# Modulation rows of the retention stage: six single products, or three pairs side by side a tile later

## The chip, the cores and the metric

One core of one Trainium2 chip runs the whole kernel. The metric is the device time of the program in microseconds, the median over several runs. Engines are named as in the profile: PE is TensorE (its matmuls), PEld its weight loads, DVE VectorE, ACT ScalarE, POOL GpSimd, SP the engine that only issues DMAs.

## What is computed

One layer of a hybrid backbone over 640 tokens of width 1024 (128 context tokens, 512 latent tokens), in float32. A mixing sub-layer (short convolution beside four heads of retention) is followed by a mixture of 32 experts. Both sub-layers are modulated by rows that depend on a conditioning vector:

```python
def modulation(cvec, w, b, dtype):
    h = jax.nn.silu(cvec.astype(jnp.float32)) @ w.astype(jnp.float32) + b.astype(jnp.float32)
    h = h.reshape(cvec.shape[0], 1, 6 * D_MODEL).astype(dtype)
    return jnp.split(h, 6, axis=-1)

def block(x, mod, s_f0, s_b0, is_grid, p):
    ...
    sh1, sc1, g1, sh2, sc2, g2 = mod
    xn = rmsnorm(x, norm_mix_g) * (1 + sc1) + sh1
    m, s_f, s_b = mixer(xn, w_in, conv_w, w_out, a_fwd, a_bwd, s_f0, s_b0, is_grid)
    x = x + g1 * m
    xn = rmsnorm(x, norm_ffn_g) * (1 + sc2) + sh2
    x = x + g2 * hier_moe(xn, w_rg, b_rg, w_re, b_re, w1, w3, w2)
    return x, s_f, s_b
```

There are two conditioning vectors (context and latent), so each of the six modulations is two rows of 1024. The retention normalises its output per head and gates it; the output projection, the gated residual, the router and the experts come after.

## The kernel before, in words

The six modulations are cut into twelve slices of 512 columns. Slices 0 to 3 are needed at the very start. Slices 4 to 9 (first gate, second shift, second scale, two slices each) are made in the retention stage, one or two per token tile (`MOD_TURNS`), and slices 10 and 11 (second gate, `LATE_MODS`) at its end.

One slice is made in two steps. `mod_slice` multiplies the two conditioning vectors (padded to 32 columns) with the 2 MB weight slice: eight products into four strips of 32 PSUM partitions of bank 6 (L1094), two products for each strip. ACT copies these partial sums to the SBUF tile `modsum` (L957, partitions 0 to 97). Then `mod_row` on PE (L1258) sums the four strips by a product with a 0/1 table of two columns, which also picks the bias row that lies in the six partitions below the sums (98 to 103). The result is two partitions of bank 7, which ACT copies to `modrow` (L971). POOL writes each pair of slices to HBM (`mod_rows_out`, L711) and reads it back spread over all partitions (`rows_back`, L719). The late slices have sums, bias and rows of their own (`late_mod` L1268, L961; `late_mod_row` L1279, L965), their rows made inside the output projection.

The order of each engine is written out by hand. For tile t, PE makes the transposes of the next tile's queries and keys (L1231, L1233), the output products of tile t (L1295 to L1298), a state update (L1189), the sums of a slice (L1094), the scores of the next tile (L1245), the row of that slice (L1258), and the transposes of the normalised output (L1314); in tile 0 a second slice and its row follow. `modsum` and bank 7 are single buffers, so ACT overwrites `modsum` only when the row before it is made, and PE makes a row only when ACT has copied the row before. The wait of `mod_row`:

```python
pe.wait_ge(mod_ev, s + 1)
if s > ADA_FIRST:
    pe.wait_ge(modrow_ev, s - ADA_FIRST)
```

Beside this DVE normalises tile t (L1801, L1802, L1805 and two products, at whose end PE may transpose: `yr_ready`), updates the forward state, and masks the scores of the next tile (`masked`, `sm_ready`), all in one order. ACT copies, squares and takes roots. SP loads the weights: each slice into a place of the ring when the slice that lay there has been used. After the stage PE projects the output (`project`, L1346, and in three split products L1135 to L1137 from tile 1 on); the late rows stand behind the first half tile. DVE multiplies with the first gate and adds the residual (L1618), then normalises with the second scale and shift. Then come the router, the sort of tokens to experts, and the stream of expert weights, 3 MB for each of 32 experts.

Of the kernel before, what the change touches and what calls it, by code (L numbers as in the profile page):

```python
# [18 lines left out]
SL = 512  # L19
# [12 lines left out]
ADA_FIRST = 4  # L32
ADA_ALL = 12
# [8 lines left out]
MOD_TURNS = ((4, 5), (6,), (7,), (8,), (9,))  # L42
LATE_MODS = (10, 11)
DVE_SUMS = (1, 3)
ROW_MODS = (4, 5, 6, 7, 8, 9)

SUM_ROWS = 98
BIASED_ROWS = SUM_ROWS + len(ROW_MODS)

# [24 lines left out]
ACT = mybir.ActivationFunctionType  # L74
# [58 lines left out]
def layer(nc, a, y_prompt, y_sample, new_f, new_b):  # L133
# [3 lines left out]
    mod_rows = nc.dram_tensor("mod_rows", (4, 2, D), F32, kind="Internal").ap()  # L137
# [4 lines left out]
    with ExitStack() as ctx:  # L142
# [70 lines left out]
        def k(name):  # L213
            lo, hi = CONSTS[name]
            return kept[:, lo:hi]
# [292 lines left out]
        def _(sp):  # L508
# [7 lines left out]
            sp.dma_start(x[:, 3:5, :], latent[:, 2:4, :]).then_inc(x_in[2], 16)  # L516
            sp.dma_start(modsum[SUM_ROWS:BIASED_ROWS, :],
                         a["b_ada"].rearrange("a (s n) -> (a s) n", n=SL)[ROW_MODS[0]:ROW_MODS[-1] + 1, :]).then_inc(b_ada_in, 16)

# [36 lines left out]
            for c in range(3):  # L556
                sp.wait_ge(mod_out[c], 16)
                sp.wait_ge(rows_in[c], 32 if c == 3 else 16)
# [10 lines left out]
            sp.wait_ge(yT_mm, NT)  # L569
            sp.wait_ge(modrow_ev, len(ROW_MODS))  # L570
            for n in (0, 1, 2, 4):
# [101 lines left out]
        def _(pool):  # L673
# [35 lines left out]
            def mod_rows_out(c):  # L709
                pool.wait_ge(modrow_ev, 2 * c + 2)  # L710
                pool.dma_start(mod_rows[c].rearrange("s (h n) -> s h n", h=2), modrow[32 * c:32 * c + 2, :, :]).then_inc(mod_out[c], 16)  # L711

# [12 lines left out]
            pool.wait_ge(o_mm, NT)  # L725
            pool.wait_ge(mod_out[0], 16)
            rows_back(0)
# [3 lines left out]
            pool.dma_start(g_ffn, a["norm_ffn_g"].partition_broadcast(P)).then_inc(gffn_in, 16)  # L731
            pool.wait_ge(mod_out[2], 16)
            rows_back(2)
            pool.wait_ge(mod_out[1], 16)
            rows_back(1)
# [22 lines left out]
            y_low(2)  # L758
            pool.wait_ge(mod_out[3], 16)
            rows_back(3)  # L760
# [55 lines left out]
        def _(act):  # L816
# [135 lines left out]
            def mod_sum(s):  # L952
                n = s - ADA_FIRST
                act.wait_ge(mod_mm, s + 1)
                if n >= 1:
                    act.wait_ge(modrow_mm, n)
                act.activation(modsum[0:SUM_ROWS, :], bank[6][0:SUM_ROWS, :], ACT.Copy).then_inc(mod_ev, 1)  # L957

# [4 lines left out]
            def late_mod_row(n):  # L963
                act.wait_ge(modrow_mm, LATE_MODS[n] - ADA_FIRST + 1)
                act.activation(late_row[96:98, n, :], bank[7 - n][96:98, :], ACT.Copy).then_inc(modrow_ev, 1)  # L965

            def mod_row(s):
                n = s - ADA_FIRST
                c = n // 2
                act.wait_ge(modrow_mm, n + 1)  # L970
                act.activation(modrow[32 * c:32 * c + 2, n % 2, :], bank[7][32 * c:32 * c + 2, :], ACT.Copy).then_inc(modrow_ev, 1)  # L971

            keys_T(0)
            for t in range(NT):
                if t + 1 < NT:
                    keys_T(t + 1)
                act.wait_ge(o_mm, t + 1)
                act.activation(q[:, t, :], bank[3][:, :], ACT.Square).then_inc(osq_done, 1)
                act.wait_ge(oms_done, t + 1)
                act.activation(hstat[:, 1, :], hstat[:, 0, :], ACT.Sqrt).then_inc(oroot_done, 1)  # L980
                mod_sum(MOD_TURNS[t][0])
                if t >= 1:
                    mod_row(MOD_TURNS[t - 1][-1])
                act.wait_ge(yT_mm, t + 1)
                act.activation(yretT[:, t, :, :], bank[5][:, :].rearrange("p (m t) -> p m t", m=CB),
                               ACT.Copy).then_inc(yT_ev, 1)
                if len(MOD_TURNS[t]) > 1:
                    mod_row(MOD_TURNS[t][0])
                    mod_sum(MOD_TURNS[t][1])
            late_mod_sum(0)  # L990
            mod_row(MOD_TURNS[-1][-1])

# [8 lines left out]
            def y_high(t):  # L1001

                if t == 1:
                    act.wait_ge(modrow_mm, ADA_ALL - ADA_FIRST)
# [11 lines left out]
            late_mod_row(1)  # L1016
            act.wait_ge(modrow_ev, ADA_ALL - ADA_FIRST)
            act.dma_start(mod_rows[3].rearrange("s (h n) -> s h n", h=2), late_row[96:98, :, :]).then_inc(mod_out[3], 16)
            y_high(1)
# [67 lines left out]
        def _(pe):  # L1087
# [160 lines left out]

            def mod_row(s):

                c = (s - ADA_FIRST) // 2
                pe.wait_ge(mod_ev, s + 1)
                if s > ADA_FIRST:
                    pe.wait_ge(modrow_ev, s - ADA_FIRST)
                if s == ADA_FIRST:
                    pe.wait_ge(b_ada_in, 16)
                at = 2 * ROW_MODS.index(s)
                pe.matmul(bank[7][32 * c:32 * c + 2, :], k("sel_rows")[0:BIASED_ROWS, at:at + 2], modsum[0:BIASED_ROWS, :],  # L1258
                          start=True, stop=True).then_inc(modrow_mm, 1)

# [11 lines left out]
            def late_mod_row(n):  # L1272

                pe.wait_ge(mod_ev, LATE_MODS[n] + 1)
                if n == 0:
                    pe.wait_ge(modrow_ev, len(ROW_MODS))
                    pe.wait_ge(mod_ev, LATE_MODS[0])
                    pe.wait_ge(b_late_in, 16 * 2)
                pe.matmul(bank[7 - n][96:98, :], k("sel_rows")[0:SUM_ROWS + 1, 0:2], late_sum[n][0:SUM_ROWS + 1, :],  # L1279
                          start=True, stop=True).then_inc(modrow_mm, 1)  # L1280
# [3 lines left out]
            for t in range(NT):  # L1284
# [222 lines left out]

            pe.wait_ge(modrow_ev, ADA_ALL - ADA_FIRST)

# [717 lines left out]
```

## Time and profile before

| | us |
|---|---|
| Median of 3 runs | 670.75 |
| Lowest and highest run | 669.83 and 670.93 |
| Span of the profiled execution | 664.1 |
| Median less span | 6.65 |

The profiled execution is given by its span, from its first to its last instruction; it has no device time of its own. Share of the span that an engine was busy: PE 91%, PEld 65%, DVE 47%, ACT 23%, POOL 23%. The chain of work that ended last is 73% PE and 17% DMA. Mean granted clock of TensorE: 0.974 of full speed.

How to read it: from 0 to 250 us lie the input norm and projection, from 250 to 296 the retention stage proper, from 296 to some 366 the output projection with norm and router, then the sort, and from 400 on the experts.

### The profile page before, as it was taken

Reading aid. Unit: us, or ns where it says so; the run is one execution under the profiler, and the core shown is the slowest. Engines: PE = TensorE matmul, PEld = TensorE weight load, DVE = VectorE, ACT = ScalarE, POOL = GpSimd, SP = SyncE. Lnnn points to the kernel's source line nnn. Section 1 sums busy time; section 2 is a strip of 40 time slices with the busy share of each in tenths; the row PEclk is TensorE's granted clock in tenths of the full one; section 3 lists DMA queues with packets and bytes.
Section 4 is the critical chain, followed back from the end, with each engine's and each line's share of the span. In section 5 each row is a group of like instructions: output and inputs, shape, how many; then the busy total and the mean of one; then the engine's idle time right before and its main releaser. Section 6 shows DMA issues by size and latency. Waiting matters only on the chain.

```text
span 664.1 us, 8989 instructions
## 1 busy us (share of the span) xinstructions
PE 605.6 (91%) x3680; PEld 430.1 (65%) x3680; DVE 312.5 (47%) x634; ACT 153.9 (23%) x297; POOL 151.4 (23%) x121
## 2 busy tenths in 40 slices
PE   3799999999999989999999799999998778887786
PEld 3479999988888875743788696555554444444342
DVE  1433118806150426636866854544544645354316
ACT  5335522113223224346221111110110000000014
POOL 0041733324333200012520102122122111111110
PEclk9989999999999999999989889999999988899998
DMA  7985340311303069878761989999999999999967
GB/s 274 386 299 209 85 159 1 127 54 74 127 0 127 23 233 389 304 270 311 281 220 63 390 314 386 414 419 418 419 417 418 419 419 419 418 418 418 410 261 280
DMA packets 50379, 183.81 MB, mean 277 GB/s; under 512 B 5860, under 2 KB 6036, under 8 KB 38944
## 3 DMA queue, kind: packets, MB, share of 16 engines
q1 hardware_dynamic: 42156, 161.59, 62.4%
q0 software_dynamic: 7216, 18.99, 8.0%
q10 hardware_dynamic: 964, 2.63, 1.1%
q8 instruction: 30, 0.49, 0.3%
q14 instruction: 13, 0.11, 0.1%
HBM read 172.79 MB, written 16.81 MB: 285 GB/s over the span
## 4 chain that ended last, share of the span: by engine, by line
PE 73%; DMA 17%; DVE 4%; SPq 3%; ACT 2%; issue 1%; DVEq 0%; ACTq 0%
PE bank L1135 12%; PE bank L1136 12%; PE bank L1137 12%; PE bank L1484 10%; DMA ring<-in_w_up_e 8%; DMA arena_ab<-in_w_up_e 4%; DMA x<-in_w_up_e 4%; PE bank L1504 4%; PE bank L1346 3%; PE bank L1094 3%; PE bank L1581 2%; PE bank L1429 2%; PE bank L1111 2%; SPq L521 1%; PE bank L1476 1%; PE bank L1189 1%
## 5 line engine op out<-in xcount | busy, mean ns | idle before, releaser
L1484 PE MATMUL bank<-ring,arena_ab 128*64 128x256 f32 x352 | 81.7, 386 | 13.9 <-DMA ring<-in_w_up_e 13.5
L682 POOL TENSOR_TENSOR w_lo<-ring,w_hi 128x1024 fp32r<-128x1024 f32 x25 | 61.3, 2452 | 112.6 <-ACT w_hi L861 112.6
L1488 PE MATMUL bank<-ring,arena_ab 128*64 128x256 f32 x352 | 81.7, 386 | 0.0
L1484 PEld LDWEIGHTS bank<-ring,arena_ab 128*64 128x64 f32 x352 | 48.0, 139 | 50.3 <-DMA ring<-in_w_up_e 22.3
L1618 DVE TENSOR_TENSOR arena_ab<-arena_ab,bank 64x256 f32<-64x256 f32 x32 | 19.5, 610 | 113.7 <-ACT arena_ab L1042 113.7
L1135 PE MATMUL bank<-arena_ab_r,w_hi 128*128 128x320 f32 x192 | 62.1, 324 | 3.0 <-DVE xn_lo L1618 2.9
L1135 PE MATMUL bank<-w_hi,arena_ab_r 128*128 128x512 f32 x160 | 63.3, 396 | 0.0
L1136 PE MATMUL bank<-w_lo,arena_ab_r 128*128 128x512 f32 x160 | 62.9, 393 | 0.0
L1137 PE MATMUL bank<-w_hi,xn_lo 128*128 128x512 f32 x160 | 62.8, 392 | 0.0
L783 POOL DMA_INDIRECT expert_out_rows<-arena_ab,row_out x32 | 32.0, 1001 | 132.6 <-DVE arena_ab L1618 132.6
L1136 PE MATMUL bank<-xn_lo,w_hi 128*128 128x320 f32 x192 | 59.9, 312 | 0.0
L1137 PE MATMUL bank<-arena_ab_r,w_lo 128*128 128x320 f32 x192 | 59.8, 311 | 0.0
L1042 ACT ACTIVATE arena_ab<-bank 64x256 f32<-64x256 f32 x32 | 12.0, 375 | 205.4 <-PE bank L1488 205.4
L861 ACT ACTIVATE w_hi<-ring 128x1024 fp32r<-128x1024 f32 x25 | 26.5, 1061 | 114.1 <-PE bank L1137 114.1
L1488 PEld LDWEIGHTS bank<-ring,arena_ab 128*64 128x64 f32 x352 | 48.0, 139 | 0.0
L1504 PE MATMUL bank<-ring,arena_ab 128*64 128x512 f32 x176 | 42.6, 605 | 0.9 <-ACT arena_ab L1046 0.9
L1135 PEld LDWEIGHTS bank<-arena_ab_r,w_hi 128*128 128x128 f32 x192 | 36.9, 192 | 6.1 <-issue 5.0
L1137 PEld LDWEIGHTS bank<-arena_ab_r,w_lo 128*128 128x128 f32 x192 | 37.0, 193 | 0.0
L1136 PEld LDWEIGHTS bank<-xn_lo,w_hi 128*128 128x128 f32 x192 | 37.0, 192 | 0.0
L1137 PEld LDWEIGHTS bank<-w_hi,xn_lo 128*128 128x128 f32 x160 | 30.0, 188 | 7.2
L1136 PEld LDWEIGHTS bank<-w_lo,arena_ab_r 128*128 128x128 f32 x160 | 30.0, 188 | 6.7
L1135 PEld LDWEIGHTS bank<-w_hi,arena_ab_r 128*128 128x128 f32 x160 | 30.1, 188 | 6.6
(288 smaller groups left out, 1089.3 us busy)
## 6 DMA issues: line engine op xcount, KB each, us to landing
ring<-in_w_ada SPq DMA_DIRECT2D x11, 2048.0 KB, 12.1
ring<-in_w_down_e SPq DMA_DIRECT2D x22, 1024.0 KB, 25.6
ring<-in_w_gate_e SPq DMA_DIRECT2D x22, 1024.0 KB, 23.1
ring<-in_w_up_e SPq DMA_DIRECT2D x22, 1024.0 KB, 26.4
ring<-in_w_in SPq DMA_DIRECT2D x6, 2048.0 KB, 8.5
arena_ab<-in_w_down_e SPq DMA_DIRECT2D x15, 512.0 KB, 24.7
x<-in_w_gate_e SPq DMA_DIRECT2D x5, 1024.0 KB, 24.8
arena_ab<-in_w_gate_e SPq DMA_DIRECT2D x5, 1024.0 KB, 24.1
```

The lines of the kernel that those rows point to most:

```text
L682: pool.tensor_tensor(as_piece(w_lo[p_ % 2], p_), piece_of(w, p_), as_piece(w_hi[p_ % 2], p_), ALU.subtract).then_inc(w_lo_ready, 1)
L783: pool.indirect_dma_start(half_rows, bass.IndirectOffsetOnAxis(ap=column, axis=0), ysb[:, p_, :], None, bounds_check=2 * 2 * TOK - 1, oob_ ...
L861: act.activation(as_piece(w_hi[piece % 2], piece), piece_of(w, piece), ACT.Copy).then_inc(w_hi_ready, 1)
L1094: last = pe.matmul(out[32 * j:32 * j + 32, :], cs[:, kt, :], w[:, kt, :], start=(kt < 4), stop=(kt >= 4))
L1135: pe.matmul(out, lhs[0], rhs[0], start=start, stop=False)
L1136: pe.matmul(out, lhs[0], rhs[1], start=False, stop=False)
L1137: return pe.matmul(out, lhs[1], rhs[0], start=False, stop=stop)
L1346: last = pe.matmul(bank[n % 4][:, :], lhs, w[:, kt, :], start=(kt == 0), stop=(kt == KT - 1))
L1484: pe.matmul(bank[2 + p_][0:BLK, 0:DE], lhs, w_gate(s)[:, kt, :], start=(kt == 0), stop=(kt == KT - 1))
L1488: last = pe.matmul(bank[2 + p_][BLK:2 * BLK, 0:DE], lhs, w_up(s)[:, kt, :], start=(kt == 0), stop=(kt == KT - 1))
L1504: last = pe.matmul(bank[6 + p_][BLK * half:BLK * half + BLK, :], hidT[:, p_, c, :], w_down(s, c)[:, SL * half:SL * half + SL], start=(c == ...
L1618: return dve.tensor_tensor(out, in0, in1, op)
```

## The change

The rows of slices 4 to 9 are made in three pairs. The sums of even slices go to `modsum` and those of odd slices to a second tile, `b_ada_all` (free in this stage), which now gets the bias rows too, by a second small DMA. `mod_row_pair(c)` makes the rows of slices 4+2c and 5+2c with two products in two neighbouring strips of bank 7 (partitions 0 and 32, or 64 and 96). Pair 0 stands in tile 1, pair 1 in tile 3, each where the single row stood, and pair 2 behind the sums of the last late slice. ACT copies a pair in one instruction of 34 partitions. POOL and ACT write each pair to HBM with two DMAs in the place of one. The two late rows, formerly both in partitions 96 and 97, are now in 96 (bank 7) and 64 (bank 6).

```diff
 LATE_MODS = (10, 11)
+LATE_AT = (96, 64)
...
+ROW_TURNS = {1: 0, 3: 1}
...
-            sp.dma_start(modsum[SUM_ROWS:BIASED_ROWS, :],
-                         a["b_ada"].rearrange("a (s n) -> (a s) n", n=SL)[ROW_MODS[0]:ROW_MODS[-1] + 1, :]).then_inc(b_ada_in, 16)
+            for rows_ in (modsum, b_ada_all):
+                sp.dma_start(rows_[SUM_ROWS:BIASED_ROWS, :],
+                             a["b_ada"].rearrange("a (s n) -> (a s) n", n=SL)[ROW_MODS[0]:ROW_MODS[-1] + 1, :]).then_inc(b_ada_in, 16)
...
             def mod_rows_out(c):
-                pool.wait_ge(modrow_ev, 2 * c + 2)
-                pool.dma_start(mod_rows[c].rearrange("s (h n) -> s h n", h=2), modrow[32 * c:32 * c + 2, :, :]).then_inc(mod_out[c], 16)
+                pool.wait_ge(modrow_ev, c + 1)
+                for half in range(2):
+                    lo = 64 * (c % 2) + 32 * half
+                    pool.dma_start(mod_rows[c][:, SL * half:SL * half + SL], modrow[lo:lo + 2, c // 2, :]).then_inc(mod_out[c], 16)
...
             def mod_sum(s):
-                n = s - ADA_FIRST
                 act.wait_ge(mod_mm, s + 1)
-                if n >= 1:
-                    act.wait_ge(modrow_mm, n)
-                act.activation(modsum[0:SUM_ROWS, :], bank[6][0:SUM_ROWS, :], ACT.Copy).then_inc(mod_ev, 1)
+                if s >= ADA_FIRST + 2:
+                    act.wait_ge(modrow_mm, (s - ADA_FIRST) // 2)
+                act.activation((modsum, b_ada_all)[s % 2][0:SUM_ROWS, :], bank[6][0:SUM_ROWS, :], ACT.Copy).then_inc(mod_ev, 1)
...
+            def mod_row_pair(c):
+                act.wait_ge(modrow_mm, c + 1)
+                part_ = slice(64 * (c % 2), 64 * (c % 2) + 34)
+                act.activation(modrow[part_, c // 2, :], bank[7][part_, :], ACT.Copy).then_inc(modrow_ev, 1)
...
                 mod_sum(MOD_TURNS[t][0])
-                if t >= 1:
-                    mod_row(MOD_TURNS[t - 1][-1])
                 act.wait_ge(yT_mm, t + 1)
                 act.activation(yretT[:, t, :, :], bank[5][:, :].rearrange("p (m t) -> p m t", m=CB),
                                ACT.Copy).then_inc(yT_ev, 1)
+                if t in ROW_TURNS:
+                    mod_row_pair(ROW_TURNS[t])
                 if len(MOD_TURNS[t]) > 1:
-                    mod_row(MOD_TURNS[t][0])
                     mod_sum(MOD_TURNS[t][1])
             late_mod_sum(0)
-            mod_row(MOD_TURNS[-1][-1])
+            mod_row_pair(2)
...
+            def mod_row_pair(c):
+
+                pe.wait_ge(mod_ev, ADA_FIRST + 2 * c + 2)
+                if c == 0:
+                    pe.wait_ge(b_ada_in, 16 * 2)
+                elif c == 2:
+                    pe.wait_ge(modrow_ev, 1)
+                for half, sums in enumerate((modsum, b_ada_all)):
+                    to = 64 * (c % 2) + 32 * half
+                    at = 2 * (2 * c + half)
+                    last = pe.matmul(bank[7][to:to + 2, :], k("sel_rows")[0:BIASED_ROWS, at:at + 2], sums[0:BIASED_ROWS, :],
+                                     start=True, stop=True)
+                last.then_inc(modrow_mm, 1)
...
-                pe.matmul(bank[7 - n][96:98, :], k("sel_rows")[0:SUM_ROWS + 1, 0:2], late_sum[n][0:SUM_ROWS + 1, :],
+                pe.matmul(bank[7 - n][LATE_AT[n]:LATE_AT[n] + 2, :], k("sel_rows")[0:SUM_ROWS + 1, 0:2], late_sum[n][0:SUM_ROWS + 1, :],
                           start=True, stop=True).then_inc(modrow_mm, 1)
...
                 s = MOD_TURNS[t][0]
+                pe.wait_ge(mod_ev, s)
                 mod_slice(s, N_IN + s, bank[6])
...
-                mod_row(s)
+                if t in ROW_TURNS:
+                    mod_row_pair(ROW_TURNS[t])
                 pe.wait_ge(yr_ready, t + 1)
...
                 for s in MOD_TURNS[t][1:]:
+                    pe.wait_ge(mod_ev, s)
                     mod_slice(s, N_IN + s, bank[6])
-                    mod_row(s)
             late_mod(1)
+            mod_row_pair(2)
             pe.wait_ge(yT_ev, NT)
-            pe.wait_ge(modrow_ev, LATE_MODS[0] - ADA_FIRST)
+            pe.wait_ge(modrow_ev, 3)
```

How PE's order changes in tile 0 (L1258 is the row; bank 5 takes the output's transposes, bank 0 those of the next queries). Before:

```order
L1094 MATMUL bank6<-ring,cs 32x512 x8
L1245 MATMUL bank2<-arena_cd 128x128 x4
L1258 MATMUL bank7<-modsum,kept 2x512
L1314 MATMUL bank5<-kept,arena_ab 128x128 x4
L1094 MATMUL bank6<-ring,cs 32x512 x8
L1258 MATMUL bank7<-modsum,kept 2x512
L1231 MATMUL bank0<-kept,arena_ab 128x128 x4
```

With the change (the row is now L1264):

```order
L1099 MATMUL bank6<-ring,cs 32x512 x8
L1250 MATMUL bank2<-arena_cd 128x128 x4
L1323 MATMUL bank5<-kept,arena_ab 128x128 x4
L1099 MATMUL bank6<-ring,cs 32x512 x8
L1236 MATMUL bank0<-kept,arena_ab 128x128 x4
```

Both rows have left tile 0. The pair stands in tile 1, between the scores and the transposes, and reads two tiles:

```order
L1250 MATMUL bank2<-arena_cd 128x128 x4
L1264 MATMUL bank7<-modsum,kept 2x512
L1264 MATMUL bank7<-b_ada_rows,kept 2x512
L1323 MATMUL bank5<-kept,arena_ab 128x128 x4
```

Tiles 0, 2 and 4 have no row ahead of their transposes any more. PE's order at the end of the stage, before:

```order
L1094 MATMUL bank6<-ring,cs 32x512 x8
L1268 MATMUL bank2<-ring,cs 32x512 x8
L1258 MATMUL bank7<-modsum,kept 2x512
L1314 MATMUL bank5<-kept,arena_ab 128x128 x4
L1268 MATMUL bank3<-ring,cs 32x512 x8
L1346 MATMUL bank0<-ring,arena_cd 128x512 x4
```

With the change:

```order
L1099 MATMUL bank6<-ring,cs 32x512 x8
L1275 MATMUL bank2<-ring,cs 32x512 x8
L1323 MATMUL bank5<-kept,arena_ab 128x128 x4
L1275 MATMUL bank3<-ring,cs 32x512 x8
L1264 MATMUL bank7<-modsum,kept 2x512
L1264 MATMUL bank7<-b_ada_rows,kept 2x512
L1356 MATMUL bank0<-ring,arena_cd 128x512 x4
```

The last pair has moved behind the late sums and stands directly ahead of the output projection.

## Rows read from the trace of the kernel before

**Rows 1.** The page's first line: span of the profiled execution, number of its instructions.

```profile
span 664.1 us, 8989 instructions
```

**Rows 2.** Windows: stretch, its length, busy us (count) of PE, PEld, DVE, ACT, POOL; clock; DMA; GB/s.

```profile
250.00:296.00 46.00, 44.44 (x336) 26.43 (x336) 26.26 (x49) 17.31 (x32) 1.09 (x2) 1.00 0.87 317
```

**Rows 3.** Timeline of PE, tile 0 (start us, busy us, engine, line, operation, count).

```profile
252.86 1.02 PE L1258 MATMUL bank<-modsum,kept 104*2 104x512 f32 x2
253.81 0.66 PE L1314 MATMUL bank<-kept,arena_ab 128*128 128x128 f32 x4
254.40 1.92 PE L1094 MATMUL bank<-ring,cs 128*32 128x512 f32 x16
257.04 1.02 PE L1258 MATMUL bank<-modsum,kept 104*2 104x512 f32 x2 [0.72 <-ACT modsum L957]
257.99 0.66 PE L1231 MATMUL bank<-kept,arena_ab 128*128 128x128 f32 x4
```

**Rows 4.** Timeline of PE, tiles 1 and 2.

```profile
264.60 1.16 PE L1245 MATMUL bank<-arena_cd 128*128 128x128 f32 x8
...
266.90 0.65 PE L1314 MATMUL bank<-kept,arena_ab 128*128 128x128 f32 x4
...
273.94 1.16 PE L1245 MATMUL bank<-arena_cd 128*128 128x128 f32 x8
275.43 1.02 PE L1258 MATMUL bank<-modsum,kept 104*2 104x512 f32 x2 [0.33 <-ACT ring L971]
276.38 0.66 PE L1314 MATMUL bank<-kept,arena_ab 128*128 128x128 f32 x4
...
277.75 0.39 PE L1295 MATMUL bank<-arena_ab,arena_cd 128*128 128x128 f32 x2
```

**Rows 5.** Timeline of PE, tile 4 and the end of the stage.

```profile
290.88 1.90 PE L1268 MATMUL bank<-ring,cs 128*32 128x512 f32 x16
292.61 1.02 PE L1258 MATMUL bank<-modsum,kept 104*2 104x512 f32 x2
...
296.05 2.38 PE L1346 MATMUL bank<-ring,arena_cd 128*128 128x512 f32 x5
```

**Rows 6.** Timeline of DVE in the same stretch.

```profile
252.45 0.69 DVE L1618 TENSOR_TENSOR arena_ab<-arena_ab,hstat 128x512 f32<-128x512 f32 x1
...
275.55 0.69 DVE L1618 TENSOR_TENSOR arena_cd<-bank,ring 128x512 f32<-128x512 f32 x1
...
291.60 0.69 DVE L1618 TENSOR_TENSOR arena_ab<-arena_ab,hstat 128x512 f32<-128x512 f32 x1
```

**Rows 7.** Timeline of ACT: the last row evacuation of the stage.

```profile
295.36 0.59 ACT L971 ACTIVATE ring<-bank 2x512 f32<-2x512 f32 x1
```

**Rows 8.** Timeline of PE: the two late rows, one after the other.

```profile
303.08 1.88 PE L1279 MATMUL bank<-arena_ab,kept 99*2 99x512 f32 x4
```

**Rows 9.** Timeline of DVE, output projection of tiles 0 and 1.

```profile
312.06 0.69 DVE L1618 TENSOR_TENSOR arena_cd<-bank,arena_ab 128x512 f32<-128x512 f32 x1 [0.54 <-PE bank L1346]
...
318.93 0.69 DVE L1618 TENSOR_TENSOR arena_cd<-bank,arena_ab 128x512 f32<-128x512 f32 x1 [0.52 <-PE bank L1346]
```

**Rows 10.** Timeline of POOL after the stage.

```profile
297.32 1.00 POOL L729 DMA_DIRECT2D arena_ab<-in_b_ada  x2
```

**Rows 11.** DMA issues, 165 to 345 us (tiles, queue, count, KB, median us to landing).

```profile
ring<-in_w_out SPq DMA_DIRECT2D x2, 2048.0 KB, 8.0
arena_ab<-mod_rows POOLq DMA_DIRECT2D x3, 1024.0 KB, 7.7
arena_ab<-in_b_ada POOLq DMA_DIRECT2D x2, 2.0 KB, 4.4
```

**Rows 12.** Timeline of SP: the load of the biases at the start.

```profile
3.58 1.00 SPq L517 DMA_DIRECT2D modsum<-in_b_ada  x1
```

**Rows 13.** Windows: a stretch at the lower clock, and one of the experts.

```profile
344.00:346.00 2.00, 2.00 (x7) 1.52 (x6) 1.86 (x6) 0.00 (x0) 0.54 (x1) 0.50 0.93 365
475.00:480.00 5.00, 5.00 (x38) 2.71 (x36) 2.38 (x4) 0.65 (x2) 0.99 (x1) 1.00 1.02 415
```

More of the change, by code:

```diff
@@ L556, in _ @@
             for c in range(3):
-                sp.wait_ge(mod_out[c], 16)
+                sp.wait_ge(mod_out[c], 32)
                 sp.wait_ge(rows_in[c], 32 if c == 3 else 16)
@@ L569, in _ @@
             sp.wait_ge(yT_mm, NT)
-            sp.wait_ge(modrow_ev, len(ROW_MODS))
+            sp.wait_ge(modrow_ev, 3)
             for n in (0, 1, 2, 4):
@@ L725, in _ @@
             pool.wait_ge(o_mm, NT)
-            pool.wait_ge(mod_out[0], 16)
+            pool.wait_ge(mod_out[0], 32)
             rows_back(0)
@@ L731, in _ @@
             pool.dma_start(g_ffn, a["norm_ffn_g"].partition_broadcast(P)).then_inc(gffn_in, 16)
-            pool.wait_ge(mod_out[2], 16)
+            pool.wait_ge(mod_out[2], 32)
             rows_back(2)
-            pool.wait_ge(mod_out[1], 16)
+            pool.wait_ge(mod_out[1], 32)
             rows_back(1)
@@ L758, in _ @@
             y_low(2)
-            pool.wait_ge(mod_out[3], 16)
+            pool.wait_ge(mod_out[3], 32)
             rows_back(3)
@@ L963, in late_mod_row @@
             def late_mod_row(n):
[L964 to L971, printed above, removed]
+                act.wait_ge(modrow_mm, 3 + n + 1)
+                act.activation(late_row[LATE_AT[n]:LATE_AT[n] + 2, n, :], bank[7 - n][LATE_AT[n]:LATE_AT[n] + 2, :],
+                               ACT.Copy).then_inc(modrow_ev, 1)
+            def mod_row_pair(c):
+                act.wait_ge(modrow_mm, c + 1)
+                part_ = slice(64 * (c % 2), 64 * (c % 2) + 34)
+                act.activation(modrow[part_, c // 2, :], bank[7][part_, :], ACT.Copy).then_inc(modrow_ev, 1)
             keys_T(0)
@@ L1003, in y_high @@
                 if t == 1:
-                    act.wait_ge(modrow_mm, ADA_ALL - ADA_FIRST)
+                    act.wait_ge(modrow_mm, 5)
                 elif t == 2:
@@ L1016, in _ @@
             late_mod_row(1)
-            act.wait_ge(modrow_ev, ADA_ALL - ADA_FIRST)
-            act.dma_start(mod_rows[3].rearrange("s (h n) -> s h n", h=2), late_row[96:98, :, :]).then_inc(mod_out[3], 16)
+            act.wait_ge(modrow_ev, 5)
+            for half in range(2):
+                act.dma_start(mod_rows[3][:, SL * half:SL * half + SL], late_row[LATE_AT[half]:LATE_AT[half] + 2, half, :]
+                              ).then_inc(mod_out[3], 16)
             y_high(1)
@@ L1247, in scores @@
                 last.then_inc(sc_mm, 1)
[L1249 to L1259, printed above, removed]
+            def mod_row_pair(c):
[10 more added lines that the diff above has]
+                last.then_inc(modrow_mm, 1)
             def late_mod(n):
@@ L1275, in late_mod_row @@
                 if n == 0:
-                    pe.wait_ge(modrow_ev, len(ROW_MODS))
-                    pe.wait_ge(mod_ev, LATE_MODS[0])
+                    pe.wait_ge(modrow_ev, 3)
+                    pe.wait_ge(mod_ev, ADA_ALL)
                     pe.wait_ge(b_late_in, 16 * 2)
-                pe.matmul(bank[7 - n][96:98, :], k("sel_rows")[0:SUM_ROWS + 1, 0:2], late_sum[n][0:SUM_ROWS + 1, :],
+                pe.matmul(bank[7 - n][LATE_AT[n]:LATE_AT[n] + 2, :], k("sel_rows")[0:SUM_ROWS + 1, 0:2], late_sum[n][0:SUM_ROWS + 1, :],
                           start=True, stop=True).then_inc(modrow_mm, 1)
@@ L1316, in _ @@
                 for s in MOD_TURNS[t][1:]:
+                    pe.wait_ge(mod_ev, s)
                     mod_slice(s, N_IN + s, bank[6])
-                    mod_row(s)
             late_mod(1)
+            mod_row_pair(2)
             pe.wait_ge(yT_ev, NT)
-            pe.wait_ge(modrow_ev, LATE_MODS[0] - ADA_FIRST)
+            pe.wait_ge(modrow_ev, 3)
             def project(t, half, steps=range(KT)):
@@ L1506, in down @@
                 last.then_inc(down_mm, 1)
-            pe.wait_ge(modrow_ev, ADA_ALL - ADA_FIRST)
+            pe.wait_ge(modrow_ev, 5)
             def finish(n):
```

## The prediction

> **What bounds the kernel now.** I read the page's first line, then the windows, then the timelines of PE, DVE, ACT and POOL around the stage, and last the DMA issues. The profiled span is 664.1 us [rows 1] and the median of the runs 670.75, 6.65 more; I make the sum against the span and take it off the median. Within the retention stage PE is busy 44.4 of 46 us, DVE 26, ACT 17 [rows 2]: PE's own order sets the pace, and what leaves that order is time, as long as no other engine becomes late. The weight loads use the DMA engines at 0.87 there, so I ask below whether they stay early.
>
> **What a row costs.** A row product takes two records of PE and 1.02 us to its end; the next instruction starts 0.95 us after it (252.86 to 253.81) [rows 3]. On top come waits. In tile 0 PE finishes the second slice's sums, waits 0.72 us for ACT's copy, then makes the row, and only at 257.99 goes on to the next queries [rows 3]. In tiles 2 and 3 it waits 0.33 us for ACT to empty bank 7 [rows 4].
>
> **Tile 0: gain 2.3.** With both rows gone, the transposes (253.81 before) wait only for DVE's product, which ends at 252.45 + 0.69 = 253.14 [rows 6], say 253.2. They take 0.59 (253.81 to 254.40), the second sums 1.9, so the next queries start at 255.7 in the place of 257.99 [rows 3]. The new wait for ACT's copy of slice 4 costs nothing: the row before waited for the same copy and ran at 252.86.
>
> **Tiles 1 to 3: gain 0.2, 1.3, 0.3.** Tile 1 takes 2.30 us from the scores to the transposes (264.60 to 266.90) [rows 4]. Scores cost 1.16: 273.94 to 275.43 less the 0.33 of waiting [rows 4]. With a pair of cost d the way is 1.16 + d. What is d? No row shows this pair. Nearest are the sums: sixteen records of L1094 take 1.92 us while two records of a row take 1.02 [rows 3]; so four strips work at once, and a pair needs two strips. From below a pair costs what one row costs, 0.95; from above, two rows in turn, 1.9. I take 0.95, since the sums have the same 512 columns and the same strips. Then tile 1 saves 2.30 − 2.11 = 0.2. Tile 2 has no row: 2.44 (273.94 to 276.38) less 1.16 is 1.3 [rows 4]. Tile 3 repeats tile 2's pattern but keeps a pair: 2.44 − 2.11 = 0.3. What would be late next is DVE in tile 2: it masks the scores at 275.55 + 0.69 = 276.24, and the output products that need them started at 277.75 [rows 4, 6]. Shifted by 1.3 they start at 276.5, so 0.2 us is left and PE stays the bound. The transposes in tile 2 also stay behind DVE's product, which is earlier still.
>
> Here a rule would say more. The row shows 1.16 for eight records of scores that follow strip work. The Trainium skill (TensorEngine Tiling (Array Packing), Key Properties) says that a change of the tiling mode drains the array; by it tiles 0, 2 and 4 lose two changes each, and their gain is a few tenths larger. This case's spacing is in keeping with it, but does not isolate it. By the rule the whole sum would be about 4.4 in the place of 4.2; DVE's mask lets only 0.2 of it through in tile 2.
>
> **The end of the stage: loss 0.75.** Before, from the row at 292.61 to the projection at 296.05 were 3.44 us: the row 0.95, transposes and late sums 2.49 [rows 5]. The transposes stay unbound: DVE's product ends at 291.60 + 0.69 = 292.29, ahead of 292.61 [rows 5, 6]. ACT's last copy of a row ran beside the late sums (295.36 to 295.95) [rows 7]. Now the pair follows those sums and the projection waits until ACT has copied it (`modrow_ev`, 3): 2.49 + 1.02 for the pair to its end + 0.6 for the copy + some 0.1 for the two handovers = 4.2. A wait that was covered is now open; queued behind it is the whole projection.
>
> **The late rows: gain 0.85.** Four records of L1279 take 1.88 us: both rows lie in the same strip [rows 8]. In two strips they cost what one does, 1.02. The gain is 0 at worst, 0.86 at best; I take the best by the argument for d. DVE is near here: it had 0.54 us of idle before residual 0, second half, and again 0.52 before the next [rows 9], so it falls 0.3 behind and catches up.
>
> **ACT** loses six copies of 0.6 and gains three, and has one more DMA to issue (0.5); it is busy 17 of 46 us [rows 2]. In tiles 1 and 3 the copy of the new sums waits for the pair. Nothing waits for that copy before the next tile's sums, several us later. Cost 0.
>
> **Queues.** SP has one more bias load at the start, 1.00 us of issue ahead of the first weights [rows 12]. Bounds 0 and 1.0. I take 0: the input (640 x 1024 x 4 bytes, 2.6 MB, some 6.3 us at the 415 GB/s of rows 13) is queued by then and keeps the DMA engines fed. POOL issues three more DMAs; two of its small ones take 1.00 us [rows 10], so 0.5 each. Two fall beside PE's work in tiles 1 and 3; the third stands ahead of the bias loads for the late rows. Before, the second of these was issued at 297.8 and landed 4.4 us on, at 302.2; PE wanted it at 303.08, 0.9 to spare [rows 8, 10, 11]. Now POOL has 0.5 more ahead of it and starts, as before, with the copy that also lets the projection go, so some 0.4 is left. Cost 0, but the cover is thin. The output weights land 8.0 us after issue [rows 11]; the first issue hangs on the sums of slice 8. Those of slice 7 end at 273.94, and a tile takes 9.5 us (266.90 to 276.38) [rows 4]: 283.4 + 8.0 = 291.4, 4.6 ahead of the projection at 296.05 [rows 5], and both ends move with PE. SP's other loads hang on PE as well.
>
> **Sum.** 2.3 + 0.2 + 1.3 + 0.3 − 0.75 + 0.85 = 4.2 us. Behind the stage PE's chain leads through projection, norm and router to the release of the expert places, so the stream of expert weights starts as much earlier, and ends so. Span 659.9; time 670.75 − 4.2 = 666.5.
>
> **Rivals.**
> 1. The pairs do not work side by side (d = 1.9; the two-column products, or their reads from two tiles, run in turn). Three pairs lose 0.95 each, the late rows gain 0: 4.2 − 2.85 − 0.85 = 0.5, time 670.2. Against it stand the sums of rows 3, four strips at a time. Chance 0.09.
> 2. A transfer is late behind the stage. If the bias loads take the 7.7 us of the row loads beside them [rows 11], PE stands 3.0 us ahead of the late rows: time 669.5; with shorter delays 667 to 669. For it: only 0.4 us of cover. Against: they are 2 KB each. Chance 0.11.
> 3. The stream of expert weights does not move. It runs at 415 GB/s with the DMA engines at 1.02 of their time [rows 13], and where it is full only its start counts. If the loads ahead of it, and not PE's releases, set that start, the gain vanishes: 670.7. Against: the first places are released by the output projection. Chance 0.06.
> 4. Slower: the lower clock. From 344 to 346 the granted clock is 0.50, that is 1.2 GHz, with PE busy all the time [rows 13]. In 2 us it starts 7 products, and each us there costs up to half a us on PE's path. What sets where these stretches fall, the rows do not tell. One more of some 3.4 us costs 1.7. To end over 0.2% slower, 4.2 + 1.3 = 5.5 us must go, which needs 11 us more of the lower clock between 296 and 400. Price at 13 us: 6.5, time 673.0. Against: nothing removed here leaves PE idle for more than 0.7 us. Chance 0.07.
>
> The forecast has the other 0.67, with a range of its own from 664.9 (one stretch of lower clock fewer, −1.6) to 668.2 (one more). 0.2% is 1.34 us, about what a measurement of this kernel can tell from no change. Faster by more than that, below 669.4: 0.67 and 0.10 of rival 2, 0.77. Within it: rivals 1 and 3 and the rest of 2, 0.15. Slower: 0.08, rival 4 with a rest for what I do not see. The range takes in rival 2 but for its worst, from 664.9 to 669.3; it leaves out rivals 1, 3 and 4, some 2 in 10.
>
> **What would show it.** In the profile after: the two products of a pair start within 0.05 us of each other and the next instruction 0.95 later; no idle of PE before a row; the queries of tile 2 (bank 0, in tile 0's turn) at 255.7; the projection at 292.7, with an idle of about 0.7 before it released by ACT's copy; the late rows in 1.0 us; POOL's bias loads landed before them. Wrong would be: a pair of 1.9; PE waiting for DVE's mask in tiles 1 to 3; PE waiting for a DMA at the late rows; the first expert loads not some 4 us earlier than now.

## The result, and the profile after

| | Before | Changed |
|---|---|---|
| Median, us | 668.87 | 662.84 |
| Lowest and highest run, us | 662.86 and 671.99 | 658.41 and 667.40 |
| Runs | 20 | 20 |
| Ratio of the times | | 0.9929 (95%: 0.9909 to 0.9949) |

The change makes the kernel faster: 0.0071 of 668.87 is 4.7 us, with an interval from 3.4 to 6.1. In twenty runs the kernel before spreads over 9 us, and its median lies 1.9 us below that of the three runs shown first. The medians differ by 6.0 us and the means of the same runs (667.81 and 662.73) by 5.1. Ratios leave out a run that lies over 1.5% above the fastest of its kernel: here only one, of the first kernel with a pair in one strip. The profiled execution of the changed kernel has a span of 660.8 us and took 663.67 as a run.

PE's timeline of the changed kernel in tiles 0 and 1 answers to [rows 3, 4] (start, busy us, engine, line, operation, tiles, count, idle before):

```profile
251.67 1.16 PE L1250 MATMUL bank<-arena_cd 128*128 128x128 f32 x8
253.10 0.66 PE L1323 MATMUL bank<-kept,arena_ab 128*128 128x128 f32 x4 [0.27 <-DVE arena_ab L1628]
253.68 1.92 PE L1099 MATMUL bank<-ring,cs 128*32 128x512 f32 x16
255.54 0.66 PE L1236 MATMUL bank<-kept,arena_ab 128*128 128x128 f32 x4
...
262.15 1.16 PE L1250 MATMUL bank<-arena_cd 128*128 128x128 f32 x8
263.24 0.59 PE L1264 MATMUL bank<-modsum,kept 104*2 104x512 f32 x1
263.25 0.59 PE L1264 MATMUL bank<-b_ada_rows,kept 104*2 104x512 f32 x1
263.67 0.59 PE L1264 MATMUL bank<-modsum,kept 104*2 104x512 f32 x1
263.67 0.59 PE L1264 MATMUL bank<-b_ada_rows,kept 104*2 104x512 f32 x1
264.20 0.66 PE L1323 MATMUL bank<-kept,arena_ab 128*128 128x128 f32 x4
```

Each product is two records. Those of the two products start within 0.01 us of each other, and the transposes follow 0.96 us after the first (263.24 to 264.20): a pair costs what a single row cost. In tile 0 the next queries start at 255.54, and the transposes now wait 0.27 us for DVE.

The same view in tile 2, where no row is left, and DVE's mask of the scores beside it:

```profile
271.25 1.16 PE L1250 MATMUL bank<-arena_cd 128*128 128x128 f32 x8
272.24 0.60 PE L1323 MATMUL bank<-kept,arena_ab 128*128 128x128 f32 x4
272.68 0.60 PE L1236 MATMUL bank<-kept,arena_ab 128*128 128x128 f32 x4
273.11 0.60 PE L1238 MATMUL bank<-kept,arena_ab 128*128 128x128 f32 x4
273.64 0.46 PE L1302 MATMUL bank<-arena_ab,arena_cd 128*128 128x128 f32 x2
...
281.80 0.46 PE L1302 MATMUL bank<-arena_ab,arena_cd 128*128 128x128 f32 x2
```

```profile
272.85 0.69 DVE L1628 TENSOR_TENSOR arena_cd<-bank,ring 128x512 f32<-128x512 f32 x1
...
281.01 0.69 DVE L1628 TENSOR_TENSOR arena_cd<-bank,ring 128x512 f32<-128x512 f32 x1
```

The transposes stand 0.99 us behind the scores. The mask ends at 272.85 + 0.69 = 273.54, and the products that read it start 0.1 us later. The four transposes ahead of them take 0.53 to the next instruction (273.11 to 273.64), the four before those 0.43 (272.68 to 273.11). So DVE has caught up with PE and holds it by some 0.1 us. The last lines are one tile later, in tile 3: the mask ends at 281.70, and the products start at 281.80, again 0.1 behind it.

PE from the late sums to the late rows, and ACT's copy in between, answer to [rows 5, 7, 8]:

```profile
286.39 1.90 PE L1275 MATMUL bank<-ring,cs 128*32 128x512 f32 x16
288.22 0.66 PE L1323 MATMUL bank<-kept,arena_ab 128*128 128x128 f32 x4
288.80 1.92 PE L1275 MATMUL bank<-ring,cs 128*32 128x512 f32 x16
290.54 0.60 PE L1264 MATMUL bank<-modsum,kept 104*2 104x512 f32 x1
...
292.31 3.67 PE L1356 MATMUL bank<-ring,arena_cd 128*128 128x512 f32 x8 [0.74 <-issue]
...
299.35 1.03 PE L1286 MATMUL bank<-arena_ab,kept 99*2 99x512 f32 x4
300.31 3.27 PE L1356 MATMUL bank<-ring,arena_cd 128*128 128x512 f32 x7
```

```profile
291.62 0.59 ACT L975 ACTIVATE ring<-bank 34x512 f32<-34x512 f32 x1 [1.63 <-PE bank L1264]
```

The profile puts the idle of 0.74 us down to "issue", but ACT's copy ends at 291.62 + 0.59 = 292.21, 0.1 before the projection starts: that is the wait for `modrow_ev`. The four records of the late rows take 1.03 us where they took 1.88 [rows 8], and the next product stands 0.96 behind them.

POOL behind the stage, the DMA issues, and DVE at the residual, for the queues:

```profile
292.50 1.00 POOL L716 DMA_DIRECT2D mod_rows<-ring  x2 [8.02 <-ACT ring L975]
293.49 0.55 POOL L724 DMA_DIRECT2D arena_ab<-mod_rows  x1
294.04 1.00 POOL L734 DMA_DIRECT2D arena_ab<-in_b_ada  x2
```

```profile
arena_ab<-mod_rows POOLq DMA_DIRECT2D x3, 1024.0 KB, 9.2
...
ring<-in_w_out SPq DMA_DIRECT2D x1, 2048.0 KB, 7.9
...
arena_ab<-in_b_ada POOLq DMA_DIRECT2D x2, 2.0 KB, 4.5
```

```profile
305.43 2.35 DVE L1956 SCALAR_TENSOR_TENSOR arena_ab<-arena_ab,arena_cd 128x1024 f32<-128x1024 f32 x2
307.70 0.68 DVE L1628 TENSOR_TENSOR arena_cd<-bank,arena_ab 128x512 f32<-128x512 f32 x1
```

The bias loads land 4.5 us after issue, and PE did not wait at 299.35. DVE had idle time ahead of residual 0's second half before [rows 9] and has none now.

Where the difference arises, by the start of the same instruction in both timelines:

| Start, us | Before | Changed | Difference |
|---|---|---|---|
| Sums of tile 0 | 249.92 | 249.82 | −0.10 |
| Next queries, tile 0 | 257.99 | 255.54 | −2.45 |
| Transposes, tile 1 | 266.90 | 264.20 | −2.70 |
| Transposes, tile 2 | 276.38 | 272.24 | −4.14 |
| Transposes, tile 3 | 285.87 | 281.28 | −4.59 |
| Output projection | 296.05 | 292.31 | −3.74 |
| Product behind the late rows | 304.89 | 300.31 | −4.58 |
| Router, tile 0 | 324.33 | 319.74 | −4.59 |
| Router, tile 1 | 338.73 | 334.13 | −4.60 |
| Router, tile 2 | 349.50 | 343.36 | −6.14 |
| Router, tile 4 | 380.70 | 374.58 | −6.12 |
| Activation of the last expert | 627.06 | 620.80 | −6.26 |

So 4.5 us are gained up to the late rows and carried unchanged to the router. The further 1.5 between router tiles 1 and 2 are no work of the change: before had a stretch at the lower clock there [rows 13], the changed kernel had none. Both profiles have stretches at the lower clock between 370 and 392 us and between 540 and 580. The changed kernel had one more near the end, where the kernel before had none at the same work (windows of the changed kernel and of the kernel before: stretch, length, busy us of PE, PEld, DVE, ACT, POOL; clock; DMA; GB/s):

```profile
629.50:632.50 3.00, 2.73 (x13) 2.73 (x14) 0.00 (x0) 0.00 (x0) 0.00 (x0) 0.50 0.39 61
```

```profile
634.00:637.00 3.00, 2.26 (x20) 2.26 (x21) 0.00 (x0) 0.00 (x0) 0.84 (x1) 1.00 0.37 132
```

Of the 24 small products that stand in these windows, PE's timeline shows in the changed kernel and before:

```profile
629.77 4.40 PE L1597 MATMUL bank<-kept 128*128 128x128 f32 x24 [3.73 <-issue]
```

```profile
634.74 2.94 PE L1587 MATMUL bank<-kept 128*128 128x128 f32 x24 [2.45 <-issue]
```

They take 1.5 us more, and the idle ahead of them is 1.3 longer. What sets this idle is not shown: over the profiles of all kernels here it lies between 2.1 and 4.8 us, with and without the change. So the 6.3 us shrink to the 3.3 by which the spans differ (664.1 and 660.8).

### The profile page after: what moved, and what is told of

It reads as the page before. It is cut to its first block, busy times and chain, and to the rows that moved or that the text cites. A ratio compares the mean times of both kernels' runs of the same rounds, so it can differ in the third digit from the quotient of the medians.

```text
span 660.8 us, 8992 instructions
## 1 busy us (share of the span) xinstructions
PE 600.3 (91%) x3680; PEld 428.8 (65%) x3680; DVE 313.1 (47%) x634; ACT 152.0 (23%) x294; POOL 153.1 (23%) x124
## 4 chain that ended last, share of the span: by engine, by line
PE 72%; DMA 14%; SPq 5%; DVE 5%; issue 1%; ACT 1%; DVEq 0%; ACTq 0%
DMA ring<-in_w_up_e 12%; PE bank L1140 12%; PE bank L1141 11%; PE bank L1142 11%; PE bank L1494 10%; PE bank L1514 5%; PE bank L1356 3%; PE bank L1099 3%; PE bank L1591 2%; SPq L525 2%; SPq L530 2%; PE bank L1439 2%; DMA x<-in_x_sample 2%; PE bank L1486 2%; PE bank L1194 1%
## 5 line engine op out<-in xcount | busy, mean ns | idle before, releaser
L1494 PE MATMUL bank<-ring,arena_ab 128*64 128x256 f32 x352 | 82.7, 389 | 16.3 <-DMA ring<-in_w_up_e 15.8
L1498 PE MATMUL bank<-ring,arena_ab 128*64 128x256 f32 x352 | 82.7, 390 | 0.0
```

Source lines behind the costliest of these rows:

```text
L1494: pe.matmul(bank[2 + p_][0:BLK, 0:DE], lhs, w_gate(s)[:, kt, :], start=(kt == 0), stop=(kt == KT - 1))
L1498: last = pe.matmul(bank[2 + p_][BLK:2 * BLK, 0:DE], lhs, w_up(s)[:, kt, :], start=(kt == 0), stop=(kt == KT - 1))
```

## The experiments

Each group of kernels ran on one chip with the kernel before beside it; ratios are to those runs. The kernel before had medians of 668.2 (17 runs), 666.45 (23) and 668.25 (17) in the three groups.

**The change again, and a pair in one strip.** First the changed kernel repeated. 

> The changed kernel once more, unaltered, for its level against the kernel before on one chip. Theory (the stage's own order sets the gain): output projection starts at 292.3 us and the late rows take 1.0, as in the profile after; time 4 to 5 us under the kernel before, ratio 0.993. Rival (the measured gain is largely luck of where TensorE's lower clock falls): the ratio comes out nearer 0.997, and the spans of profiled executions differ by as much as the stretches of lower clock do.

Measured: 662.85, ratio 0.9905 (0.987 to 0.994), projection at 292.26. The result repeats.

Then both rows of a pair go to one strip, as four columns of which each product fills two (the table `sel_four` has zeros in the others):

```diff
-                    to = 64 * (c % 2) + 32 * half
-                    at = 2 * (2 * c + half)
-                    last = pe.matmul(bank[7][to:to + 2, :], k("sel_rows")[0:BIASED_ROWS, at:at + 2], sums[0:BIASED_ROWS, :],
-                                     start=True, stop=True)
+                    to = 64 * (c % 2)
+                    at = 4 * (2 * c + half)
+                    last = pe.matmul(bank[7][to:to + 4, :], k("sel_four")[0:BIASED_ROWS, at:at + 4], sums[0:BIASED_ROWS, :],
+                                     start=(half == 0), stop=(half == 1))
```

> The two rows of a pair go to the same strip (four columns, the second product accumulated onto the first), all else as in the change. Theory (side by side is worth one row for each pair): from a pair's first product to the next instruction 1.8 us in the place of 0.95, tiles 1 and 3 and the end of the stage 0.85 longer each, projection at 294.9 in the place of 292.3; time 2.6 us above the change (ratio to before about 0.997). Rival (only the removed waits count, strips do nothing): pair as long as in the change, projection at 292.3.

Measured: 663.05, ratio 0.9901 (0.9863 to 0.994), no slower than the change. But the pair took 1.81 us. The loss was hidden by something else: all of the stage started 2.1 us earlier. ACT's copy and the DMAs of the rows follow the rows to their new partitions; the other edit is that the table of constants has 24 more columns (96 bytes for each partition), which moves the tiles behind it. Its control is the changed kernel with 24 unused columns:

```diff
+    parts["spare"] = np.zeros((P, 24))
```

> The change with 24 unused columns in the table of constants, which moves the tiles behind it in SBUF by 96 bytes; nothing else. It is the control for the run with one strip, whose table was as much wider and whose split products of the input projection started every 227 ns in the place of 231. Theory (the place of the tiles does that): products of the projection every 227 ns, the retention stage 2.1 us earlier, projection of the output at 290.1; time 2 to 2.5 us under the change. Rival (something of the one strip itself, or chance of a run): 231 ns as in the change, time as the change.

Measured: 659.73, ratio 0.9875 (0.9832 to 0.9917). Beside it the one strip again. 

> The run with both rows of a pair in one strip again, beside its control on the same chip. Theory (a pair side by side costs one row, in one strip two): output projection 2.5 us later than in the control (292.6 against 290.1), time 2.5 us above the control. Rival (the two products need not be in different strips): both times the same within 0.5 us.

Measured: 662.6, ratio 0.9936 (0.9909 to 0.9962). PE's timeline of it in tile 1:

```profile
261.17 1.02 PE L1268 MATMUL bank<-modsum,kept 104*4 104x512 f32 x2
262.03 1.02 PE L1268 MATMUL bank<-b_ada_rows,kept 104*4 104x512 f32 x2
262.98 0.66 PE L1327 MATMUL bank<-kept,arena_ab 128*128 128x128 f32 x4
```

The pair takes 262.98 − 261.17 = 1.81 us and not 0.96. The projection starts at 292.69 in place of 290.00, 2.69 later for three pairs: 0.90 for each. Side by side is worth what the prediction took, and rival 1 falls by a measurement. One thing is left open by this pair alone: in one strip the second product also adds onto the result of the first. The next experiment has no such adding.

**The late rows in one strip.** Only the late rows go back to one strip: `LATE_AT = (96, 96)`. 

> The change with both late rows in the strip of partitions 96, as before. Theory (the strips are what makes them overlap): the two late rows take 1.88 us in the place of 1.03, and the projection's next product starts 1.81 after the first of them in the place of 0.96. Rival (they overlap since they go to different banks): 1.03 as in the change.

One run, 661.3. The time of one run can't carry 0.85 us; its PE timeline can:

```profile
299.53 1.88 PE L1286 MATMUL bank<-arena_ab,kept 99*2 99x512 f32 x4
301.34 3.70 PE L1356 MATMUL bank<-ring,arena_cd 128*128 128x512 f32 x8
```

1.81 us to the next product, 0.96 in the change: 0.85, the term of the prediction. Here the two products write to two banks and neither adds onto the other, so what costs the second 0.85 us is the common strip.

**The open wait at the end.** The last pair is made ahead of the last late sums, so that ACT's copy has cover again:

```diff
+            mod_row_pair(2)
             late_mod(1)
-            mod_row_pair(2)
```

> The last pair stands ahead of the sums of the last late slice, so that ACT's copy of it runs beside those sums. Theory (0.74 us of open wait at the end of the stage): no idle of PE before the projection, which starts at 291.6 in the place of 292.3; time 0.7 us under the change. Rival (the wait is covered by something else that is late at the same point, such as the transposes' copy or the output weights): projection still at 292.3.

Measured: 662.62, ratio 0.9925 (0.9896 to 0.9954). PE's timeline:

```profile
289.20 2.27 PE L1275 MATMUL bank<-ring,cs 128*32 128x512 f32 x14
291.40 3.70 PE L1356 MATMUL bank<-ring,arena_cd 128*128 128x512 f32 x8
```

The idle is gone and the projection starts 0.86 us earlier than in the repeated change (292.26). In the time this cannot be told from it: the two intervals overlap almost wholly. The kernel labelled `pair_first_wide` was, against its name, this same kernel once more, for one run. 

> The last pair ahead of the last late sums, once more, for its profile alone. Theory (the open wait of 0.74 us is closed, and the drain between transposes and sums is no dearer): output projection at 291.4, no idle before it. Rival: the 0.86 us of the first run came from elsewhere, projection at 292.3.

It took 661.6, with the projection at 291.37: the 0.86 on PE's path repeats.

**The pairs in the tile of their sums.** The pairs side by side, but pair 0 behind the second sums of tile 0 and pair 2 in tile 4; thus the "tile later" undone. ACT's copy of pair 0 is placed to match.

```diff
-ROW_TURNS = {1: 0, 3: 1}
+ROW_TURNS = {2: 1}
...
                     late_mod(0)
+                    mod_row_pair(2)
...
                 for s in MOD_TURNS[t][1:]:
                     pe.wait_ge(mod_ev, s)
                     mod_slice(s, N_IN + s, bank[6])
+                    mod_row_pair(0)
             late_mod(1)
-            mod_row_pair(2)
```

> The pairs stay side by side, but each is made in the tile of its second sums, not a tile later: pair 0 at the end of tile 0, pair 1 in tile 2, pair 2 ahead of the last transposes. Theory (the tile between sums and row takes away the wait for ACT's copy, which is worth 0.7 us in tile 0 only; at the end the early pair closes the open wait): PE idle 0.7 us before pair 0, 0.1 before pair 1, none before the output projection, which starts at about 292.3. Rival (the delay by a tile is worth little beside the pairing): no idle before pair 0 and the projection at 291.6 or earlier.

Measured: 664.67, ratio 0.9945 (0.9909 to 0.9981). Two rows of PE's timeline:

```profile
256.75 0.59 PE L1265 MATMUL bank<-modsum,kept 104*2 104x512 f32 x1 [0.72 <-ACT b_ada_rows L961]
...
283.81 0.46 PE L1303 MATMUL bank<-arena_ab,arena_cd 128*128 128x128 f32 x2 [0.80 <-DVE ring L1630]
```

DVE's mask in tile 3:

```profile
283.02 0.69 DVE L1630 TENSOR_TENSOR arena_cd<-bank,ring 128x512 f32<-128x512 f32 x1
```

The wait of 0.72 us for ACT's copy is back in tile 0, as before [rows 3]. The projection starts at 293.52, 1.2 later than in the change. The second row was not foreseen: in tile 3, which now has no pair, PE waits 0.80 us for DVE's mask, which ends at 283.71; the products start 0.1 behind it. The same 0.1 lies between mask and products in the change. So there too PE starts when the mask lets it, and the pair in tile 3 costs far less than its 0.96, since most of it stands where PE would wait.

**Does PE's path set the end?** Forty unused products of 128 columns ahead of the projection:

```diff
+            for _ in range(40):
+                pe.matmul(bank[0][:, 0:P], ident, ident, start=True, stop=True)
```

> The change with 40 products of 128 columns (identity, result overwritten) put ahead of the output projection: 4.3 us more of PE's path at 0.107 us each. Theory (what the stage loses or gains passes through to the end one to one): projection at 296.6, time 4.3 us above the change, ratio to before 1.000. Rival (the stream of expert weights takes up part of it): time less than 2 us above the change, the first expert starting 4.3 later but the last one not.

Measured: 673.15, ratio 1.006 (1.003 to 1.009), 10.3 above the repeated change. PE's timeline:

```profile
292.29 9.17 PE L1333 MATMUL bank<-kept 128*128 128x128 f32 x80 [0.78 <-ACT ring L975]
301.30 1.88 PE L1358 MATMUL bank<-ring,arena_cd 128*128 128x512 f32 x4
```

I had mis-sized the pad: each product is two records, and the forty cost 9.0 us (292.29 to 301.30). What was to be learnt holds: 9.0 us on PE here come out as 10.3 at the end (the two ratios leave some 3 us of doubt on that), the last expert's activation starts at 630.85 in place of 620.80, and the stream of expert weights gives nothing back that could be seen. Rival 3 falls. Here the profile also names ACT's copy (L975) as what the same wait is for.

**What moving the tiles does by itself.** The unused 24 columns in the kernel before. 

> The kernel before with the table 24 columns wider and nothing else. Theory (the split products start faster wherever the tiles lie 96 bytes further, whatever stands in the retention stage): products every 227 ns, output projection at 293.8 in the place of 296.05, time 2.3 us or more under the kernel before (ratio 0.996). Rival (it needs the change as well): 231 ns, ratio 1.000.

Measured: 663.86, ratio 0.9938 (0.9911 to 0.9964); the projection starts at 293.70 in place of 296.05. PE's path accounts for 2.35 of the 4.4 us by which the medians differ; the interval (2.4 to 5.9 us) begins about there, and where the rest comes from is not shown. And 16 unused columns (64 bytes) in the changed kernel. 

> The change with 16 unused columns, 64 bytes, in the place of 24 columns, 96 bytes. Theory (what counts is the place of the tiles modulo 64 bytes, which 64 bytes do not alter): products of the input projection every 231 ns, output projection at 292.3, as in the change. Rival (what counts is something else, such as the table's own width): every 227 ns, 290.0.

One run, 665.07; the projection starts at 293.26, 0.95 later than in the change. The cause is seen in the input projection. Thirteen neighbouring split products there, first and last (every third row has the line shown), of the kernel before, of the change with 24 unused columns, and with 16:

```profile
179.81 0.39 PE L1135 MATMUL bank<-w_hi,arena_ab_r 128*128 128x512 f32 x1
...
182.58 0.39 PE L1135 MATMUL bank<-w_hi,arena_ab_r 128*128 128x512 f32 x1
```

```profile
179.86 0.39 PE L1141 MATMUL bank<-w_hi,arena_ab_r 128*128 128x512 f32 x1
...
182.58 0.39 PE L1141 MATMUL bank<-w_hi,arena_ab_r 128*128 128x512 f32 x1
```

```profile
180.14 0.40 PE L1141 MATMUL bank<-w_hi,arena_ab_r 128*128 128x512 f32 x1
...
182.94 0.40 PE L1141 MATMUL bank<-w_hi,arena_ab_r 128*128 128x512 f32 x1
```

Twelve steps take 2.77, 2.72 and 2.80 us: one product each 231, 227 and 233 ns. Over the 480 products of this shape, 4 ns are 2 us. The change itself leaves this spacing as it was: in its profile the same twelve steps take 2.78 us, and the sums of tile 0 start within 0.10 us of before. What of the placement matters is open: two other offsets were tried, and they went opposite ways.

**Both together.** The last pair first, and 24 unused columns. 

> Both things together that gained by themselves: the last pair ahead of the last late sums, and the table of constants 24 columns wider. Theory (the gains stand in different stretches of PE's path and add up): output projection at 289.1 (292.3 less 2.3 for the place in SBUF less 0.9 for the closed wait); time 3 us under the change, 7.5 to 8.5 under the kernel before (ratio 0.988). Rival (the stream of expert weights or DVE takes one of them): time no lower than with the wider table alone (ratio 0.9875 there, 290.0).

Measured: 659.26, ratio 0.9884 (0.9843 to 0.9924), with the projection at 289.22, the earliest of all. It cannot be told in time from the unused columns alone (0.9875, 0.9832 to 0.9917).

## Why the prediction was right and wrong

The direction and the size of the gain were right, and so was most of the mechanism, with one small step off (DVE's mask, below). The time of 662.84 lies outside the range, 664.9 to 669.3, and 3.7 below the 666.5.

**The step that failed is the last of the sum, "time 670.75 − 4.2 = 666.5".** It takes the median of three runs as the level of the kernel before. Twenty runs, those three among them, give 668.87; in all 77 runs of it here the median is 667.85 and 15 are at or above 669.83, the lowest of the three. The sign was in the prediction's own first paragraph: "6.65 more" than the span. In the 20 runs of the changed kernel 1.80 to 3.05 us lie around the span, mostly 1.8 to 2.0, and in 57 later runs of the kernel before 1.6 to 3.2. By that, a span of 664.1 belongs to a run of about 666 to 667, and most of the 6.65 was the difference between a quick execution and three long ones. From 668.87 the same sum gives 664.7. That mends half of the miss: 1.8 us remain, more than the one stretch of lower clock that the range allowed for.

**The range failed with it.** Its own ends were one stretch of lower clock more or fewer; it held the level for certain and had no term for a spread of 9 us between executions. As a ratio the forecast was 666.5 / 670.75 = 0.9937, inside both measured intervals (0.9909 to 0.9949, and 0.987 to 0.994). By the traces 4.5 us is the gain, 0.9933 of 668.87. Why the medians differ by 6.0 is not shown; the means differ by 5.1, and the interval of the ratio (3.4 to 6.1 us) holds all three.

Term by term, predicted and measured:

| Term | Predicted | Measured | From |
|---|---|---|---|
| Tile 0 | 2.3 | 2.35 | table of starts, less the 0.10 at its top |
| Tile 1 | 0.2 | 0.25 | same |
| Tile 2 | 1.3 | 1.44 | same |
| Tile 3 | 0.3 | 0.45 | same |
| End of stage | −0.75 | −0.85 | same |
| Late rows | 0.85 | 0.84 | same |
| Sum | 4.2 | 4.48 | |

Tile 0: the transposes waited for DVE till 253.10 (predicted 253.2), the queries came at 255.54 (255.7). A pair cost 0.96 (0.95). The end: from the first late sums to the projection it was 5.17 us before (290.88 to 296.05) and is 5.92 now (286.39 to 292.31), exactly 0.75. The 0.1 more arises ahead of them, between the transposes of tile 3 and the last sums of slice 9 (3.37 us, 281.28 to 284.65, where it was 3.26), where the output products now start on the end of DVE's mask. The wait opened as foreseen.

Tile 2 gave more than its 1.3, since the scores cost less than the 1.16 that the prediction read from rows with a wait behind them. In this one kernel the same eight scores take 1.09 us to the next instruction if that is a pair in strips (262.15 to 263.24) and 0.99 if it is a transpose (271.25 to 272.24). So 0.07 of the difference is a mis-sized cost, and 0.10 goes with what follows the scores. The Trainium skill (TensorEngine Tiling (Array Packing), Key Properties) says that a change of the tiling mode drains the array; the trace is in keeping with it, and by this pair of rows a change costs 0.10 us here. That it is the mode and nothing else about the next product, no run isolates. Four transposes take 0.58 if strips follow (253.10 to 253.68) and 0.44 if transposes do (272.24 to 272.68), but the first four stand behind a wait, so that this pair of rows is not a clean one.

The sum by that rule, 4.4, was the nearer one, in part by luck. The prediction gave two changes fewer to tiles 0, 2 and 4. In tile 0 the transposes wait for DVE. In tile 4 PE's order is sums, transposes, sums with and without the row, so no change falls away, and nothing was gained there.

DVE's mask did not quite hold as forecast. The prediction had 0.2 us left in tile 2; there the products start 0.1 us behind the end of the mask, the same distance as where PE openly waits for it (283.71 to 283.81), and the transposes ahead of them take 0.1 longer. So nothing was left, and PE loses some 0.1 us to it in tile 2 and as much on the way into tile 4. That PE would wait for the mask is among the prediction's own signs of being wrong; the loss is small beside the gain. The experiment with the pairs in their own tile shows what it would become: without its pair, tile 3 waits 0.80 us. ACT, SP and POOL cost nothing, as taken. POOL's cover stayed thin: it issues the two bias loads from 294.04 to 295.04, they land 4.5 us on, and PE wants them at 299.35. That leaves a few tenths at most, and no wait is seen.

**The rivals.** 1 (not side by side) was refuted by the timeline and by the one strip. 2 (a late transfer) did not come: no idle at the late rows, though the spread loads beside them landed in 9.2 us and not 7.7 [rows 11]. 3 (the stream doesn't move) was refuted: SP's first two loads of an expert's gate weights are issued 3.75 and 4.60 us earlier (327.29 and 335.27 in place of 331.04 and 339.87), the last expert moved with the router, and the pad went through whole. 4 (slower through the lower clock) did not come; but its mechanism is in both profiles, worth 1.5 us in the one at 343 and 1.5 in the other at 629, in places that shift from one execution to the next.

## What to carry over

Two small products whose results lie in different strips of TensorE cost one (0.96 us where two in the same strip cost 1.81), even from different tiles; but put the copy that follows the last of them behind other work, or it opens a wait. When work leaves the pacing engine, look at which engine is next: here DVE's mask had caught up after 1.4 us of gain in one tile. Before a gain of a few us is taken off a time, compare the time with the profiled span: if more lies between them than around other runs' spans, the level is not known, and the forecast should be a ratio with the spread of executions in its range. A variant that adds or moves constants needs a control that only moves the tiles.

## What the runs showed of the hardware that was not expected

- The spacing of the 128x512 split products of the input projection depends on where tiles lie: 231 ns as built, 227 with 96 bytes more ahead of them in each partition, 233 with 64. The unused columns alone took the kernel before from 668.25 to 663.86, ratio 0.9938, nearly as much as the change did.
- An unused float32 product of 128 columns costs 0.225 us (forty in 9.0), as two records.
- Both profiles have stretches at 1.2 GHz (granted clock 0.50) between 370 and 392 us and between 540 and 580. Besides these, one fell at 343 in the profile of before, with none near it in that of the change, and one at 629 in the latter. The stretch there made 24 small products take 4.40 us in place of 2.94.
